# Six conditioning columns read during the scan's rounds, three loaded between late weight rows

## The edit

Six more columns become early ones (38, so 50 are late). They are read behind rounds 2 (two), 3, 4, 5 and 6 (one each), counting rounds from 0. Their places 9, 10 and 11 are used twice for this and each is loaded again after its read. Of the late columns, layer 0's groups 2 and 3 read one less each and group 4 two more; between layer 0's gathers and layer 1's, six fewer are read. SyncE loads 12 instead of 14 ahead of the first 12 behind w_o's rows, three between the late weight rows, and 23 instead of 30 behind these.

```diff
--- before.py
+++ after.py
@@ -93,7 +93,7 @@
 
 PE_COLS = 40
 FIRST_COLS = 40
-EARLY_COLS = 32
+EARLY_COLS = 38
 
 OWN_COLS = 3
 COND_SLOTS = OWN_COLS + 4
@@ -110,7 +110,8 @@
 
 GLU_COLS, OUT_COLS, QUERY_COLS = (2, 1, 1, 1, 1, 1, 1, 1), (2, 1, 1, 1, 2, 1, 1, 1), (1, 1, 1, 1, 1, 1, 1, 0)
 BEFORE_GLU, BEFORE_QUERY = 4, 2
-assert sum(GLU_COLS + OUT_COLS + QUERY_COLS) + BEFORE_GLU + BEFORE_QUERY == EARLY_COLS
+AMID_ROUNDS = {2: 2, 3: 1, 4: 1, 5: 1, 6: 1}
+assert sum(GLU_COLS + OUT_COLS + QUERY_COLS) + BEFORE_GLU + BEFORE_QUERY + sum(AMID_ROUNDS.values()) == EARLY_COLS
 
 C_SETS = (1, 2, 3, 4)
 
@@ -119,7 +120,8 @@
 FIRST_BY_POOL, SECOND_BY_POOL = 16 * 3 * 2 * STEP, 16 * 2 * 2 * STEP
 LAST_PLACE = 16
 
-PHASE_COLS = (0, 3, 4, 4, 3)
+PHASE_COLS = (0, 3, 3, 3, 3)
+BEHIND_LATE_ROWS = {2: 1, 4: 1, 5: 1}
 COND_AT = {}
 for _group in COND_GROUPS:
     for _n in _group:
@@ -468,7 +470,7 @@
         FREE_BY = [None] * 3 + [(s_direct, 1)] * 2 + [(s_pulse, 2 * k + 2) for k in range(4)] + \
             [(s_cpe, FIRST_SLOTS.index(len(cond0) + k) + 1) for k in range(4)] + [(s_state, 2 * KC)] * 4 + [None]
         ROW_PLACES = [0, 1, 2, 17, 12] + [(0, 1, 2, 17, 12, 3, 4, 5)[k % 8] for k in range(ROWS_N - ROWS_AHEAD)]
-        EARLY_PLACES = [9, 10, 11, 6, 7, 12, 3, 4, 5, 8, 13, 14, 15, 16, 9, 10, 11, 12, 8, 13, 14, 15, 16, 9, 10, 11, 12, 8, 13, 14, 15, 16]
+        EARLY_PLACES = [9, 10, 11, 9, 10, 11, 6, 9, 10, 11, 7, 12, 3, 4, 5, 8, 13, 14, 15, 16, 9, 10, 11, 12, 8, 13, 14, 15, 16, 9, 10, 11, 12, 8, 13, 14, 15, 16]
         assert len(EARLY_PLACES) == EARLY_COLS
         PLACE_USERS = [[("row", _n) for _n in range(ROWS_N) if ROW_PLACES[_n] == _k] +
                        [("early", _n) for _n in range(EARLY_COLS) if EARLY_PLACES[_n] == _k] for _k in range(len(PLACES))]
@@ -719,7 +721,8 @@
             load_columns(12)
             for i in range(len(LATE_ROWS)):
                 load_late(i)
-            load_columns(30)
+                load_columns(BEHIND_LATE_ROWS.get(i, 0))
+            load_columns(23)
             sp.wait_ge(s_final, 1)
             sp.dma_start(out_t, row_work).then_inc(s_out, 16)
             sp.wait_ge(s_out, 16)
@@ -1367,6 +1370,9 @@
                     for k in range(4 * ch - 4, 4 * ch):
                         v.scalar_tensor_tensor(direct[:, k, 0], ident[:], dcol[:, k:k + 1], direct[:, k, 0], ALU.mult, ALU.add)\
                             .then_inc(s_direct_d, 1)
+                if ch in AMID_ROUNDS:
+                    dve.wait_ge(s_silu, 2)
+                    early_columns(AMID_ROUNDS[ch])
 
             def gated(m):
 
@@ -1610,7 +1616,7 @@
                 scales(MIX1)
                 st.sync()
 
-            COLUMN_AT = ((), (11, 15, 19), (15, 19, 23, 27), (9, 11, 15, 19), (1, 3, 7, 9, 11, 15, 17, 19, 25),
+            COLUMN_AT = ((), (11, 15, 19), (15, 19, 25), (9, 13, 19), (1, 3, 7, 9, 11, 15, 19, 25, 27, 29, 31),
                          (1, 2, 4, 5, 7, 8, 10, 11, 13, 14, 16))
 
             def beside(g):
@@ -1681,17 +1687,17 @@
             do(v.reciprocal(rsum, rsum))
             v.tensor_tensor(probs[:], probs[:], rsum.unsqueeze(2).broadcast_to([P, 4, KEYS_N]), ALU.mult)\
                 .then_inc(s_pn, 1)
-            late_columns(7)
+            late_columns(3)
             cond_bias(4)
             scales(FFN1)
             st.sync()
-            late_columns(3)
+            late_columns(2)
             late_columns(1)
             x_update(SEEN, window(SEEN), 8)
             part_squares(window(SEEN), OWN, SEEN + 1)
             part_root(3, window(SEEN), OWN)
             part_modulate(FFN1, hT[:, :, window(SEEN)], OWN, s_hf)
-            late_columns(5)
+            late_columns(4)
             late_columns(1)
             dve.wait_ge(s_pqt, 1)
             v.tensor_copy(qT[:, :, window(SEEN)], bank[TURN_BANK][:, 0:KC * OWN].rearrange("p (a t) -> p a t", a=KC))\
```

## What the kernel has to compute

```python
cond = (silu(c) @ w_cond + b_cond).reshape(B, N_COND, D_MODEL)      # 16 vectors of 1024
for i in range(DEPTH):                                              # two layers
    m = cond[:, 6 * i:6 * i + 6]
    h = modulate(rmsnorm(x, norm_mix[i]), m[:, 0], m[:, 1])
    y = s5_mixer(h, ...) if i < N_A else window_attention(h, k_sh, v_sh, ...)
    x = x + m[:, 2][:, None, :] * y
    h = modulate(rmsnorm(x, norm_ffn[i]), m[:, 3], m[:, 4])
    x = x + m[:, 5][:, None, :] * peer(h, ...)                      # gathers 128 expert rows of u and v per token
    if i == N_A - 1:
        k_sh, v_sh = shared_kv(x, kv_norm, cond[:, 12], cond[:, 13], w_kv, cos, sin)
return modulate(rmsnorm(x, final_norm), cond[:, 14], cond[:, 15])
```

## The kernel as it stood

| | before |
|---|---|
| time, median of 3 runs | 914.61 us (913.01 to 916.32) |
| the profiled execution: its time, its span | 912.08 us, 910.2 us |
| spans of the eight cores | 767.3 to 910.2 us; the slowest is core 3, the second slowest 864.3 us |
| busy: PE, DVE, ACT, POOL | 50%, 65%, 27%, 29% |
| moved by DMA | 304.94 MB, mean 335 GB/s |
| chain that ended last: DMA, PE, DVE | 57%, 17%, 9% |

### Its profile

The page is one execution under the profiler, slowest core; times in us unless marked ns, Lnnn a source line. Parts: engine busy times, 40 slices in busy tenths (PEclk is TensorE's granted clock), DMA queues, the critical chain, the costliest instruction groups (busy, mean ns, idle before and its releaser), DMA issues.

```text
span 910.2 us, 11222 instructions; the slowest of 8 cores (767.3 to 910.2 us)
## 1 busy us (share of the span) xinstructions
PE 458.9 (50%) x3964; PEld 228.4 (25%) x3964; DVE 588.5 (65%) x1337; ACT 241.9 (27%) x665; POOL 266.1 (29%) x314
## 2 busy tenths in 40 slices
PE   4897798791333363335445343333545444713445
PEld 1484487680000030002111020100221111311113
DVE  6997776676456567666764548656455447987654
ACT  6864121221112222313132121123132113112122
POOL 1289021103233333333332223323232200023440
PEclk9999899996555555555566555555555755675556
DMA  8999889999999999999999999999999999999995
GB/s 270 331 314 280 300 273 318 342 332 344 340 328 343 332 352 342 344 358 361 338 350 349 347 371 345 343 349 351 337 351 346 341 337 302 331 315 329 413 422 228
DMA packets 60438, 304.94 MB, mean 335 GB/s; under 512 B 8928, under 2 KB 11104, under 8 KB 35808
## 3 DMA queue, kind: packets, MB, share of 16 engines
q0 software_dynamic: 34128, 216.35, 68.3%
q1 hardware_dynamic: 25536, 87.17, 28.5%
q10 hardware_dynamic: 720, 0.71, 0.3%
HBM read 304.07 MB, written 0.13 MB: 334 GB/s over the span
## 4 chain that ended last, share of the span: by engine, by line
DMA 57%; PE 17%; DVE 9%; issue 7%; POOL 5%; ACT 3%; SPq 1%; POOLq 0%; DVEq 0%; ACTq 0%
DMA big<-uv_tab,big 51%; PE upper L1974 4%; POOL big L588 4%; PE lower L1730 3%; DMA big<-w_cond 3%; DVE pT_before L1489 3%; DMA ring<-w_out 2%; ACT big L979 1%; PE lower L1786 1%; DMA ring<-w_glu 1%; PE lower L1822 1%; ACT act_gelu L974 1%; PE lower L2087 1%; PE upper L1866 1%; DMA big<-big 1%
## 5 line engine op out<-in xcount | busy, mean ns | idle before, releaser
L1974 PE MATMUL upper<-big 128*32 128x256 f32 x1536 | 201.7, 609 | 381.9 <-ACT big L979 378.2
L769 POOL DMA_INDIRECT big<-uv_tab,big x192 | 201.3, 1048 | 515.7 <-PE upper L1974 368.1
L1489 DVE SCALAR_TENSOR_TENSOR pT_before<-big,inner 128x1024 bf16<-128x1024 f32 x96 | 117.2, 1221 | 150.5 <-DMA big<-uv_tab,big 134.3
L1489 DVE SCALAR_TENSOR_TENSOR big<-big,inner 128x1024 bf16<-128x1024 f32 x96 | 117.2, 1221 | 100.9 <-DMA big<-uv_tab,big 72.2
L1974 PEld LDWEIGHTS upper<-big 128*32 128x32 f32 x1536 | 44.4, 138 | 528.9 <-issue 524.9
L974 ACT ACTIVATE act_gelu<-big 128x1 f32<-128x1 f32 x192 | 39.0, 203 | 454.8 <-DVE big L1489 246.2
L1730 PE MATMUL lower<-big,ring 128*128 128x160 f32 x384 | 59.4, 313 | 9.8 <-ACT big L814 4.8
L979 ACT ACTIVATE big<-big,act_gelu 128x32 f32<-128x32 f32 x192 | 61.7, 321 | 6.6
L1730 PEld LDWEIGHTS lower<-big,ring 128*128 128x128 f32 x384 | 55.5, 198 | 13.2 <-issue 8.7
L1143 DVE SCALAR_TENSOR_TENSOR big<-big,c_row 128x1024 f32<-128x1024 f32 x30 | 35.9, 1219 | 5.0 <-DMA big<-w_cond 5.0
L588 POOL DMA_DIRECT2D big<-big x72 | 34.5, 494 | 0.0
(11 more groups left out here) (345 smaller groups left out, 729.7 us busy)
## 6 DMA issues: line engine op xcount, KB each, us to landing
cring<-w_cond SPq DMA_DIRECT2D x33, 512.0 KB, 9.1
big<-w_cond POOLq DMA_DIRECT2D x27, 512.0 KB, 11.5
cond_late<-w_cond SPq DMA_DIRECT2D x27, 512.0 KB, 9.7
big<-w_cond SPq DMA_DIRECT2D x24, 512.0 KB, 12.7
ring<-w_glu SPq DMA_DIRECT2D x8, 512.0 KB, 8.2
ring<-w_out SPq DMA_DIRECT2D x8, 512.0 KB, 9.5
ring<-peer_wq SPq DMA_DIRECT2D x8, 512.0 KB, 10.3
big<-peer_wq SPq DMA_DIRECT2D x8, 512.0 KB, 7.2
```

Source lines behind the costliest of these rows:

```text
L769: nc.gpsimd.indirect_dma_start(gathered[:, n % GATHERS], None, UV_TAB[g // SEEN], bass.IndirectOffsetOnAxis(ids[:, g % 3, s:s + 1], 0), bo ...
L1489: v.scalar_tensor_tensor(dump[n % 2], gathered[:, k, 0:D], 1.0, h_tok, ALU.mult, ALU.mult, accum_out=act_sum[:, g % 2, s:s + 1]).then_inc( ...
L1974: done = mm(sums(g)[OWN * q:OWN * q + OWN], spread[:, g % 2, s], gathered[:, k, D + QUARTER * q:D + QUARTER * q + QUARTER], start=s == 0, ...
```

## Expected

Where the change adds work, DVE's scan and the transfers beside it were taken to share the limit. 3.4 + 3.0 - 3.0 - 0.5 = +2.9 us on 914.6 gave 917.5 us, range 909 to 925 us.

## Timing with the edit

About level: a run takes 0.43% more time than it did.

The changed kernel takes 918.27 us (median of 13 runs, 913.94 to 921.36); the kernel before, timed beside it, 913.86 us (median of 13, 911.75 to 916.85). The ratio is 1.0043, 95% interval 1.0024 to 1.0063: slower by about 4 us. The profiled execution took 919.07 us, that of before 912.08 us, so this pair of traces differs by more than the medians do.

What follows compares the result with a forecast made beforehand.

Steps and rivals of the forecast that it cites:

- The scan, +3.4 us: At the scan's end: six column reads on DVE, 7.3 us, less 3.2 us of idle time and a little more: +3.4 us.
- Six more columns ahead of the gathers, +3 us: Ahead of the gathers: six more columns, 9.1 us of transfers, hardly fill the hole and meet w_glu and w_out transfers: +3 us.
- The mechanism named for it: In the scan: GpSimd issues loads in order, later ones wait for reads amid the rounds, so the 5.2 us hole hardly fills.
- Fewer columns beside layer 0's gathers, -3.0 us: Beside layer 0's gathers, DMA at 0.99: 24 instead of 26 late columns loaded ahead of the late weight rows: -3.0 us.
- Behind layer 0, -0.5 us: Behind layer 0: DVE reads six fewer columns, 7.3 us, but the chain runs through PE's products: only -0.5 us.

## Review

### Why the prediction held, point by point

The prediction had 917.5 us, 2.9 us above the time then known of the kernel before; measured were 918.27 us and a rise of 4.4 us. The range, 909 to 925 us, held both directions; it was the chances that leaned to slower by over 0.3% (0.48). The rise was 0.43% when first timed and 0.27% when timed again, so even that side is narrow. The forecast was the sum of four terms, and the total is better than its parts: the longer scan was charged with 3.4 us that no run shows at the end of the kernel, and the six extra loads with less than they cost. In that the sum was lucky.

**The scan, +3.4 us.** Six column reads of 1.22 us each, 7.3 us, stand in the scan's rounds, less the waits that they can use up. In the first pair of traces the scan ends at 125.5 instead of 122.7 us, +2.8 us: reads one behind another start 1.15 us apart, six are 6.9 us, and all the idle time of DVE ahead of the sixth round (3.16 us) and the 0.90 us wait within it were used. The prediction took 1.22 us for a read and only part of the 0.90 us, so it was 0.6 us too large there. These waits differ between executions; in eight traces the scan ends at 120.7 to 122.8 us without reads in it and at 124.8 to 127.0 us with them. Right as to the scan. Whether the end of the kernel feels it is another matter: with six of the old 32 early columns read amid the rounds and nothing else changed, the kernel took 1.0009 times the kernel before (0.9976 to 1.0041), which neither shows nor excludes it; and with all 38, reading six amid the rounds was faster than reading them behind the scan (919.02 against 921.31 us).

**Six more columns ahead of the gathers, +3 us.** This is the main cause of the rise, and the term was set too small. Six columns are 3.1 MB, 9.1 us at 346 GB/s, and the stretch behind the scan was already near full (DMA share 0.97 and 1.01). The clean evidence is kernels timed on one chip that all have the new late loads (those of the last 56 or 50 columns, by SyncE). With 32 early columns the kernel took 917.50 us; with 38 and no read amid the rounds 921.31 us, 3.8 us more (5.1 by the ratios to the kernel before); with 38, six of them read amid the rounds and the loads in an order in which none is held up in GpSimd's queue, 919.02 us, 1.5 us more (3.2 by the ratios). In both, all eight cores took longer (median spans, by 2.4 to 7.3 us and by 0.5 to 5.8 us). So the six columns cost about 3 to 5 us by the ratios, and the change adds the held loads to that. In the kernel with 38 and no read amid the rounds DVE's waits for early columns rose from 2.4 to 12.4 us, and the chain of waits runs through their transfers (19.08 and 22.89 us in a row), so what ends last is the transfers and not the reads.

The start of the gathers cannot size the term. In the first pair of traces the first gather came 12.8 us later (217.27 against 204.48 us), but it scatters from one execution to the next: with 32 early columns it is at 204.5 to 213.0 us in three traces, with 38 at 211.3 to 219.8 us in five.

The mechanism named for it, that loads issued in order wait for reads amid the rounds and so leave the hole in the transfers from 100 to 125 us open (DMA share 0.79 before), was right in its first half. From 90 to 120 us GpSimd issued six of these loads, seven before, and seven more only in the last 5 us of the scan. GpSimd's in-order issues wait for the reads amid the rounds (5.59 us ahead of one issue), the hole did not fill (238 and 272 GB/s from 100 to 125 us in two traces, 263 before), and DVE's waits for early columns rose from 5.0 to 21.4 and 8.8 us. But it was not what the time hangs on. With the places in another order the hole filled (327 against 272 GB/s on the same chip) and the kernel took 918.46 instead of 919.79 us, 1.3 us less (1.6 by the ratios, whose intervals overlap; less on all eight cores). The bytes had to pass before the gathers in either case.

**Fewer columns beside layer 0's gathers, -3.0 us.** The prediction counted 1.5 us back for each of two columns that are no longer loaded ahead of the late weight rows, where DMA is at 0.99. With only this part of the change the kernel took 0.9965 times the kernel before (0.9932 to 0.9998), 3.2 us less by the ratio and 1.3 us by the medians. Right in sign, and the size fits, within an interval of 0.2 to 6.2 us. From the first gather to layer 0's last update that kernel's trace has 549.1 us, those of the first pair 550.5 us before and 545.7 us after.

**Behind layer 0, -0.5 us.** DVE reads six fewer columns there, 7.3 us, and the prediction gave next to nothing for it, since the chain runs through PE and not through DVE. From layer 0's last update to the end 155.2 us became 154.3 us, and over eight traces that time is 154.8 to 155.5 us with the old number of columns there and 154.3 to 156.8 us with six fewer. (The reason given is a little too simple: in the trace with the late loads alone the chain also passes 6.9 us of column reads on DVE behind the products, and its 155.5 us are no longer than the others.) Right, and this is the other half of the main cause: six columns left a stretch in which their transfers were free. From 775 to 800 us the DMA share fell from 0.99 to 0.78 (268 instead of 330 GB/s) and nothing came earlier for it, while the same 3.1 MB went to a stretch where each has to be waited for.

So the account of the measured outcome is this. The kernel became slower because six columns, 3.1 MB, were moved from a stretch where their transfers were free to one ahead of layer 0's gathers where they are waited for. By the ratios to the kernel before: the new late loads alone, with two columns fewer beside layer 0's gathers, stand at 0.9965, about -3 us; with the six columns ahead of the gathers, read amid the rounds with no load held, the kernel stands at 1.0000 and 1.0010 on two chips; with the order of loads of the change, which holds some back, at 1.0027 and 1.0043. So the late loads give 3 us, the six columns take 3 to 4 us and the held loads 1 to 2 us. The longer scan is no cause that shows. How the 4 us divide to better than 1 or 2 us stays open.

### What to carry to other kernels

In a kernel bound by transfers, ask of each byte where it is moved from as well as where to: a transfer in a stretch whose chain runs through compute can be free, and to take it away then gives nothing back (here 0.78 instead of 0.99 of DMA's share, and the stage as long as before). Moved to a stretch with a DMA share near 1 it costs time (here six columns, 9.1 us of transfers, cost the end 3 to 5 us by the ratios), even with a hole somewhere in that stretch. And when a queue issues in program order, a load that waits for a late read holds all behind it; sort the loads by when their places come free, but price the held time by what the next consumer waits for, not by the bytes missed.

### What the runs showed of the hardware that was not expected

The slowest core moves its last gathers at a higher rate than all those before them, with the same DMA share of 1. The windows of the kernel before, late in the span:

```profile
820.00:840.00 20.00, 8.74 (x62) 2.67 (x62) 14.43 (x24) 4.29 (x15) 7.42 (x6) 0.50 1.00 328
840.00:860.00 20.00, 9.62 (x66) 3.37 (x66) 14.54 (x25) 3.67 (x14) 9.22 (x7) 0.50 1.01 404
860.00:880.00 20.00, 8.69 (x68) 1.86 (x64) 12.56 (x24) 4.20 (x16) 9.89 (x9) 0.50 1.02 422
```

It is 328 GB/s until 840 us and 404 and 422 GB/s behind it, and in all eight traces 401 to 425 GB/s from 860 to 880 us. The other cores of the same execution say what ends there. Core 2's transfers run at 322 GB/s until 840 us and stop (70 GB/s from 840 to 860 us; its span is 854.3 us). Core 0 ends at 767.3 us, and core 1, with 333 GB/s from 720 to 740 us, moves its last gathers at 419 GB/s:

```profile
720.00:740.00 20.00, 11.75 (x104) 6.40 (x100) 17.97 (x41) 5.83 (x17) 0.00 (x0) 0.59 1.00 333
780.00:800.00 20.00, 11.92 (x86) 4.05 (x90) 17.34 (x30) 5.20 (x20) 11.19 (x9) 0.50 1.01 419
```

Cores 4 to 7 all end between 853 and 865 us and stay at 332 to 348 GB/s from 780 to 840 us, while all four are at work. In the second trace of the changed kernel core 2 still moves 338 GB/s from 840 to 860 us, and core 3 has 339 and 347 GB/s there and 425 from 870 us on. (Each core's times count from its own first instruction.) So in these traces the rate of a core rises by about a quarter once one particular other core has stopped moving data, core 0 for core 1 and core 2 for core 3. That is read from the order in time; no run changed when a core ends. The Trainium skill, "DMA: Bandwidth & Descriptors", section "Specifications", gives about 358 GB/s as the limit of HBM for one core when two share a stack and 435 GB/s as that of the fabric. The traces agree in the main: 346 GB/s on average beside layer 0's gathers, with slices of the span at up to 371 GB/s, which lie above the first figure and count here as measured, and 422 GB/s just under the second.

Starts within one kernel scatter more than its time does: the changed kernel's first gather was at 217.27 us in one trace and at 212.29 us in another, with spans of 917.3 and 916.5 us. A stage that ends late is partly caught up behind, so the stage times of one pair of traces are not to be added up to the result.
